# A decoder trunk on one core: output projections normed per tile, down-projections by halves of the channels, layer B's projections in one stage

### What is the reference?

```python
for layer in range(DEPTH):
    a = rmsnorm(h, p['g_mix_pre'][layer])
    # layer 0: retention + memory attention of a @ w_in_a; layer 1: forgetting attention over shared K/V
    ...
    h = h + rmsnorm(o, p['g_mix_post'][layer])          # o = concat(...) @ w_out
    f, buf = conv_ffn(rmsnorm(h, p['g_ffn_pre'][layer]), p['w_ffn_up'][layer], ...)
    h = h + rmsnorm(f, p['g_ffn_post'][layer])
# between the layers: k, v, logf = rmsnorm(h, g_kv) @ w_kv_shared; and z = rmsnorm(h, g_mix_pre[1]) @ w_in_b
# conv_ffn: u = a @ w_up; causal depthwise conv of width 3; (gelu(gate) * val) @ w_down
```

### What was edited?

- **Last tile stacked.** The ninth tile has only 64 real rows. In every projection, its lo part is put in the other 64 rows of a_hi, so that two matmuls per k do the work of three; DVE then adds the two halves of the result (`fold`). This holds for w_in_a too.
- **project_out** takes the place of `project` for both output projections. Its loop is over tiles, with all 1024 columns (4 MB of weights, split once, in SBUF). The norm of o, the residual, the pre-norm, the transposes and the split for `ffn_up` are done tile by tile beside the products. `ffn_up` finds its operand in SBUF.
- **ffn_up** loses its rows. It splits y itself (ACT y_hi, DVE y_lo) and stores two arrays, by POOL, in pieces of 512 bytes.
- **ffn_down** goes over two halves of the FFN channels; in each, over the tiles with all 1024 columns. The first half's results are kept in SBUF (`part`); in the second they are added, normed, added to h and stored. y_hi and y_lo are loaded ready. In layer A it also makes the operand of the next stage: norm without gain, eight transposes, split, store.
- **project_b** does w_kv, the gates and w_in_b in one stage from that operand, which it loads once; the gain of each norm is multiplied into the weights as they are split.
- `normalise`, `gates`, the scratch arrays o and f, and the 22 stores of zeros in setup are gone.

The order of the new stages is written out by `merge`, which runs several generators per engine in the order of the times that they yield.

```diff
 project():
+    stacked = tiles == TILES
+            def add(n):
+                dve.wait_ge(w_used, n * KD + KD)
+                need(dve, z_out, copies(n - 1, T1) if not first(n) else 0)
+                nc.vector.tensor_copy(fold[:], g.ps[NS:P, bank(T1)]).then_inc(folding, 1)
+                dve.wait_ge(folding, n + 1)
+                nc.vector.tensor_tensor(fold[:], g.ps[0:NS, bank(T1)], fold[:], ALU.add).then_inc(fold_done, 1)
...
-                        nc.tensor.matmul(o, al, w_hi[:, k], start=(k == 0), stop=False)
-                        nc.tensor.matmul(o, ah, w_hi[:, k], start=False, stop=False)
+                        if stacked and t == T1:
+                            nc.tensor.matmul(o, ah, w_hi[:, k], start=(k == 0), stop=False)
+                        else:
+                            nc.tensor.matmul(o, al, w_hi[:, k], start=(k == 0), stop=False)
+                            nc.tensor.matmul(o, ah, w_hi[:, k], start=False, stop=False)
...
+def project_out(g, a, w, src, residual, post, pre, h_out):
+    WS, K2 = 4, 2
+    XS, YS = 3, 3
+    def load_w(sp):
+        yield -29.5
+        for i, (n, j) in enumerate(PIECES):
+            need(sp, w_lo_done, K2 * (i - WS + 1))
+            sp.dma_start(raw[:, i % WS], w[n, :, j * K2:j * K2 + K2, :]).then_inc(w_in[i % WS], 16)
+            yield -29.0 + i
...
+    def pe_cat(pe):
+        for t in range(TILES):
+            yield T(t - 1) - 0.5
+            pe.wait_ge(cat_in[t % XS], 16 * (t // XS + 1))
...
+    def pe_products(pe):
+        for t in range(TILES):
+            yield T(t)
+            pe.wait_ge(cat_lo, 2 * t + 2)
+            need(pe, o_normed, t - 1)
...
+    def pe_norm(pe):
+        for t in range(TILES):
+            yield T(t + 2) - 0.2
+            r = R(t)
+            pe.wait_ge(n_done, t + 1)
...
 ffn_up():
-                    nc.vector.tensor_tensor(y[:, u], cp[:, 0], cp[:, 1], ALU.mult).then_inc(y_done, 1)
+                    nc.vector.tensor_tensor(cp[:, 0], cp[:, 0], cp[:, 1], ALU.mult).then_inc(y_done, 1)
+                    dve.wait_ge(y_hi_done, f + 1)
+                    need(dve, y_stored[u], 32 * i)
+                    nc.vector.tensor_tensor(y_lo[:, u], cp[:, 0, 0:SEQ], y_hi[:, u, 0:SEQ].bitcast(F32),
+                                            ALU.subtract).then_inc(y_lo_done, 1)
...
-                    pool.wait_ge(y_done, f + 1)
-                    pool.dma_start(at(y_t, f)[:, 0:TOK], y[:, u]).then_inc(y_stored[u].sem, 16)
+                    pool.wait_ge(y_lo_done, 2 * f + 2)
+                    for dst, src in ((yh, y_hi), (yl, y_lo)):
+                        pool.dma_start(at(dst.rearrange("t p k c -> k p t c"), f), src[:, u].bitcast(
+                            F32).rearrange("p (t c) -> p t c", c=P)).then_inc(y_stored[u].sem, 16)
...
+def ffn_down(g, yh, yl, w_down, residual, post, h_out, operand=None):
+    KH = KF // 2
+    WS = 4
+    ORDER = (0, TILES - 1) + tuple(range(1, TILES - 1))
+    items = [(p, t) for p in range(2) for t in ORDER]
+    def pe_turn(pe):
+        yield T(TILES)
+        for i, t in enumerate(ORDER if operand else ()):
+            yield T(TILES + i + 2) - 0.2
...
+def project_b(g, operand, w_f, b_f, weights, logf_out, f_out):
+    chunks = [(i, n) for i, (_, _, count, _) in enumerate(weights) for n in range(count)]
+    ORDER = (0, TILES - 1) + tuple(range(1, TILES - 1))
...
 build():
-        project(g, a, d["w_out_a"], D // NC, TILES, columns(o, TILES), rows=dict(src=tiles(cat), plain=True))
+        project_out(g, a, d["w_out_a"], tiles(cat), tiles(d["x"]), d["g_mix_post"][0], d["g_pre"][2], h1)
...
+        project_b(g, operand, d["w_f"], d["b_f"], [(d["w_kv"], d["g_pre"][4], 2 * NF // NC, d["kv"]),
+                                                  (d["w_in_b"], d["g_pre"][1], D // NC, z_b)], d["logf"], f_row)
...
-        normalise(g, None, h3, residual=(tiles(f), d["g_ffn_post"][1]), h_out=tiles(d["y"]))
```

More of the change, by code:

```diff
@@ L353, in turn @@
             last.then_inc(self.turned, 1)
[L356 to L386, removed]
 def project(g, a, w, n_chunks, tiles, outs, silu=(), rows=None):
@@ L487, in body @@
                                             ALU.subtract).then_inc(lo_done, 1)
+                if stacked and not first(n):
+                    add(n - 1)
                 if made and first(n):
@@ L494, in _ @@
                     made.dve_step(dve, i)
-            repeat(dve, n_chunks, body)
+            if silu:
+                for n in range(n_chunks):
+                    body(n)
+            else:
+                repeat(dve, n_chunks, body)
+            if stacked:
+                add(n_chunks - 1)
         @block.tensor
@@ new lines, in load_y, with y_loads @@
+    def load_y(sp):
+        yield -30.0
+        g.clear_old(sp)
+        for x, (p, t) in enumerate(items):
+            yield T(x - 1) + 0.5 if x > 1 else -28.5
+            if x >= 2:
+                need(sp, *done(x - 2))
+            sp.dma_start(y_hi[:, x % 2].bitcast(F32), yh[t, :, p * KH:(p + 1) * KH]).then_inc(y_in[x % 2], 16)
+            if t < T1:
+                sp.dma_start(y_lo[:, x % 2].bitcast(F32), yl[t, :, p * KH:(p + 1) * KH]).then_inc(y_in[x % 2], 16)
+    def y_loads(x):
+        return 16 * sum(2 if items[m][1] < T1 else 1 for m in range(x % 2, x + 1, 2))
@@ new lines, in pe_products @@
+    def pe_products(pe):
+        for x, (p, t) in enumerate(items):
+            yield T(x)
+            pe.wait_ge(y_in[x % 2], y_loads(x))
+            if x >= 3:
+                need(pe, *freed(x - 3))
+            b = 2 * (x % 3)
+            for k in range(KH):
+                if t == ORDER[0]:
+                    pe.wait_ge(w_lo_done, p * KH + k + 1)
+                hi, lo = y_hi[:, x % 2, k], y_lo[:, x % 2, k]
+                for n in range(N):
+                    o = g.ps[:, b + n]
+                    if t < T1:
+                        nc.tensor.matmul(o, lo, w_hi[:, k, n], start=(k == 0), stop=False)
+                    nc.tensor.matmul(o, hi, w_hi[:, k, n], start=(k == 0 and t == T1), stop=False)
+                    last = nc.tensor.matmul(o, hi, w_lo[:, k, n], start=False, stop=(k == KH - 1))
+                if x == TILES - 1:
+                    last.then_inc(w_used, 1)
+            if x != TILES - 1:
+                last.then_inc(z_done, 1)
@@ L1570, in _ @@
-            pe.wait_ge(zt_done, 3)
-            for t in range(TILES):
-                last = nc.tensor.transpose(g.ps[:, 0, t * H_FOX:t * H_FOX + H_FOX], zt[:, t * P:t * P + P],
-                                           g.ident[0:H_FOX, 0:H_FOX])
-            last.then_inc(z_done, 1)
-            pe.wait_ge(lf_done, 1)
-            flat = lf[:, 0:PT].rearrange("p t h -> p (t h)")
-            nc.tensor.matmul(g.ps[:, 1, 0:PT * H_FOX], g.later[:], flat, start=True, stop=True).then_inc(sums_in, 1)
@@ L1736, in page_gates @@
     g.close()
-def merge(*programs):
-    waiting = [[next(program), n, program] for n, program in enumerate(programs)]
-    while waiting:
-        soonest = min(waiting, key=lambda w: w[:2])
-        try:
-            soonest[0] = next(soonest[2])
-        except StopIteration:
-            waiting.remove(soonest)
 def attend(g, z, kv, fgt_row, mem_k, mem_v, logf, pages, cache_k, cache_v, cache_mem_kt, cache_mem_v, fg_in_dram, t_in,
```

931 lines of the change are left out of this document (663 added, 268 removed).

### What did one profiled run look like?

How to read it: one execution, slowest core, us unless ns; L and a number is a source line. 1 busy time by engine, 2 the same in 40 slices (tenths; PEclk the granted TensorE clock), 3 DMA queues, 4 the chain that set the end, 5 groups by cost and what they waited for, 6 DMA issues and landing times. The chain is left out here.

```text
span 3962.6 us, 49524 instructions
## 1 busy us (share of the span) xinstructions
PE 3263.7 (82%) x18418; PEld 2655.1 (67%) x18418; DVE 1441.0 (36%) x2425; ACT 982.7 (25%) x1900; POOL 277.1 (7%) x596
## 2 busy tenths in 40 slices
PE   6997666789999699888776777787675999996995
PEld 5885444579999678676663333333364999995884
DVE  3114532264444323150314444443124444444133
ACT  4221121242222123151402222222123222222232
POOL 0000000000000000000100000000110100110000
PEclk9996567889999899999888998888787999998997
DMA  5213314331111165251318999899735211214454
GB/s 182 91 69 98 91 42 150 125 143 65 65 65 65 65 172 158 89 223 38 124 48 284 334 316 313 303 313 316 273 120 194 75 65 65 72 53 135 125 161 171
DMA packets 273499, 580.15 MB, mean 146 GB/s; under 512 B 26337, under 2 KB 141058, under 8 KB 262578
## 3 DMA queue, kind: packets, MB, share of 16 engines
q1 hardware_dynamic: 240018, 462.09, 34.8%
q0 software_dynamic: 28128, 96.95, 6.7%
q10 hardware_dynamic: 5184, 18.88, 1.2%
HBM read 476.78 MB, written 101.05 MB: 146 GB/s over the span
## 5 line engine op out<-in xcount | busy, mean ns | idle before, releaser
L1309 PE MATMUL ps<-a_lo,ffn_up_w_hi 128*128 128x364 f32 (+1 forms) x2112 | 482.8, 332 | 19.6 <-DVE a_lo L335 19.6
L1309 PE MATMUL ps<-a_hi,ffn_up_w_hi 128*128 128x364 f32 (+1 forms) x2112 | 481.1, 331 | 0.0
L1309 PE MATMUL ps<-a_hi,ffn_up_w_lo 128*128 128x364 f32 (+1 forms) x2112 | 480.8, 331 | 0.0
L517 PE MATMUL ps<-project_w_hi,a_lo 128*128 128x512 f32 x1040 | 413.7, 398 | 28.1 <-DVE project_w_lo L486 28.1
L518 PE MATMUL ps<-project_w_hi,a_hi 128*128 128x512 f32 x1040 | 409.3, 394 | 0.0
L519 PE MATMUL ps<-project_w_lo,a_hi 128*128 128x512 f32 x1040 | 409.1, 393 | 0.0
L1309 PEld LDWEIGHTS ps<-a_lo,ffn_up_w_hi 128*128 128x128 f32 x2112 | 372.1, 190 | 21.5 <-DVE a_lo L335 21.5
L1494 PE MATMUL ps<-ffn_down_w_hi,ffn_down_y_lo 128*128 128x512 f32 x792 | 312.7, 395 | 79.3 <-DVE ffn_down_w_lo L1469 79.2
L1309 PEld LDWEIGHTS ps<-a_hi,ffn_up_w_hi 128*128 128x128 f32 x2112 | 372.1, 190 | 0.0
L1309 PEld LDWEIGHTS ps<-a_hi,ffn_up_w_lo 128*128 128x128 f32 x2112 | 371.8, 190 | 0.0
L1495 PE MATMUL ps<-ffn_down_w_hi,ffn_down_y_hi 128*128 128x512 f32 x792 | 311.5, 393 | 0.0
(11 more groups left out here) (295 smaller groups left out, 3998.9 us busy)
## 6 DMA issues: line engine op xcount, KB each, us to landing
attend_kr<-in_cache_kt SPq DMA_DIRECT2D x256, 384.0 KB, 7.1
attend_vr<-in_cache_v SPq DMA_DIRECT2D x256, 384.0 KB, 5.3
ffn_down_yr<-y_t SPq DMA_DIRECT2D x36, 1408.0 KB, 7.3
ffn_up_raw<-in_w_up SPq DMA_DIRECT2D x44, 1024.0 KB, 5.1
y_t<-ffn_up_y POOLq DMA_DIRECT2D x44, 544.0 KB, 3.0
ffn_down_raw<-in_w_down SPq DMA_DIRECT2D x44, 512.0 KB, 7.0
attend_fg<-fg SPq DMA_DIRECT2D x32, 384.0 KB
z_a<-project_z POOLq DMA_DIRECT2D x45, 256.0 KB, 2.3
```

The source lines that it names most:

```text
L517: nc.tensor.matmul(o, al, w_hi[:, k], start=(k == 0), stop=False)
L1309: last = nc.tensor.matmul(g.ps[:, 3 * x + j, 0:cn], w, m[:, k, c0:c0 + cn], start=(k == 0 and n == 0), stop=(k == KD - 1 and n == 2))
```

### What were the times without the change?

| | us |
|---|---|
| median of 3 runs | 3949.49 (3947.42 to 3955.3) |
| the profiled execution | 3964.32 |
| its span | 3962.6 |
| PE busy | 3263.7 (82%) |
| DVE, ACT, POOL busy | 1441.0, 982.7, 277.1 |

### What was expected?

PE's matmul pace, plus each stage's unoverlapped head, holes and tail, was taken as the bound. Terms -2 - 13 + 56 - 82 - 8 - 66.5 - 79 = -194.5 us gave 3769.8 profiled, median 3756; range 3722 to 3806.

### Faster or slower?

Change in run time: -4.1%.

The changed kernel takes 3793.64 us (median of 4, 3789.26 to 3800.03) beside 3952.39 us for the kernel before (4 runs, 3947.42 to 3967.09): a ratio of 0.9594, with a 95% interval of 0.9563 to 0.9624. The prediction was 3756 in a range of 3722 to 3806. The sign is right and the time lies in the range, but the gain is 159 us where the sum gave 194.5, and the time lies above 3785, the upper end that the prediction gave its own mechanism. The profiled execution of the changed kernel took 3791.31 us, its span is 3789.6.

What follows compares the result with a forecast made beforehand.

Steps and rivals of the forecast that it cites:

- rival A: project_out's norms aren't hidden behind PE's products; a tile takes 16 us, adding 48 us: 3804 us; chance 0.12.
- w_in_a: First projection: 64 matmuls dropped, 14.5 us, less 1.3 for adding the halves at the end; together -13 us.
- ffn_down: Down-projections: layer A 298 us against 306 (-8); layer B with the last norms 282.4 against 306.1 + 42.9 (-66.5).
- an item of 15 us as cover: In ffn_down, the norms of the other tiles are each covered by an item's products of 15 us.
- holes in the second halves: Sign that the prediction is wrong: PE has holes in the second halves of ffn_down; no size given.
- the ring: ffn_down's head: four weight slots, each refilled some 6 us after emptying; first item ends at 29 us, perhaps priced too low.
- project_out: Output projections: 24 + 94.1 + 14.4 + 2 + 17 = 151.5 us each against 123.7; +56 us for both.
- rival B: project_out's head is short and the clock doesn't fall: both heads 12 us shorter, restarts cheaper, 3726 us; chance 0.12.
- ffn_up: Up-projections: waiting for normed rows goes; head 11.4, tail 19, sum 560 us against 601.3; -82 us for both.
- Rival C: ffn_up is bound by the loop over POOL: at 7.4 us an issue, chunks take 28.4 us, kernel 3966; chance 0.03.
- project_b: Merged stage between the layers: 271 us against 350.1, -79 us, with head 12 and waits around the gates' chain 2.
- rival D: In project_b PE waits for each step of the gates' chain; 20 us come back, 3776; counted within the forecast's 0.68.

Runs made afterwards that it cites:

- e1: Changed kernel with the residual-row load issued behind the next item's y loads in the second half of both down-projections; 3774.76 us, ratio 0.9541 to the kernel before.
- e6: e1 plus the second item's y loaded behind nine weight pieces in both down-projections, and six weight slots for four in layer B; 3764.35 us, single run.
- e3: Changed kernel with w_in_a alone unstacked, its ninth tile doing three matmuls per k again; that stage 273.4 us, kernel 3811.03 us, single run.
- e8: Changed kernel with four more unused squarings per tile on ACT in both output projections, making the norms later; 3825.95 us, one run.
- e2: Changed kernel with the second tile of the mixer's output loaded ahead of the weights in both output projections; 3783.26 us, ratio 0.9561 to the kernel before.
- e9: Changed kernel with the edits of e1, e5 and e6, plus project_out's third tile loaded ahead of gains and residual rows; 3727.95 us, ratio 0.9427 to the kernel before.
- e4: Changed kernel with POOL storing y_hi and y_lo three times per chunk in both up-projections; 3816.45 us, single run.
- e5: Changed kernel with project_out's second tile loaded behind two weight pieces, gains and residual rows behind all eight; 3774.71 us, ratio 0.9544 to the kernel before.

### Why was the prediction right, and where it was off?

**In the range, but not by its own account.** 3794 lies above 3785. The range reached further, to 3806, only because of rival A, and rival A didn't happen. So it is luck that the range holds the time. What is right is the mechanism of the other five rows of the table, with a wrong count in w_in_a; what the sum missed is above all one cost in the two rows of `ffn_down`.

**ffn_down is the step that failed.** Layer A was put at 29 + 243.9 + 7.2 + 18 = 298. By the starts of the matmuls the first item ended at 31.7, the other 1078 matmuls took 244.3, transposes and holes among them 20.4, the tail 21.0. So 13.2 of the 19.4 us are holes (9.9 of waiting for y, most of the rest the half clock behind the longest), 2.7 the head, 3.0 the tail. Layer B: 31.5, 244.3, 11.0 of holes, 9.0, against 29, 243.9, 0 and 9.5. The prediction wrote that the norms have an item of 15 us as cover. For PE's transposes this is right. But it didn't ask what else waits for a norm: the residual load does (in layer B for the store after it), it sits in SP's queue, and the loads of y sit behind it. And the sum has half clock once per stage, where a hole brought it again. The item beside which it matters most isn't 15 us but 10, since the stacked tile comes second. I had named holes in the second halves as a sign of being wrong, but gave them no price. e1 shows this cause and its size, 26 us over the kernel. The head was 2.7 and 2.5 us over its 29, as the text feared of the ring; in layer B, e6 takes that back and more, with six slots and late y together.

**w_in_a** was a counting error: 64 matmuls dropped where there are 40, since the projection has 5 chunks of 512 columns, not 8. 40 x 0.226 = 9.0, less 1.5 for the adding: 7.5, as measured, and e3 gives it back to 0.1 us. The adding beside the products is free within that, as written.

**project_out** was right in sum, 151.5 predicted, 149.9 and 151.2 measured, in part because errors cancel: tile 0's products start 26.7 and 28.1 us in, not 24, the tail is 15.6 us, not 17, and the restart cost less than 2.0, with three products of tile 0 at half clock, 0.75. The head is set by the order of the queues that rival B denied. The bandwidth was not the reason that I gave, though. Timelines of the kernel after, SP and PE:

```profile
640.23 8.42 SPq L1249 DMA_DIRECT2D project_out_raw<-in_w_out_a  x4
...
648.69 0.43 SPq L1238 DMA_DIRECT2D project_out_rows_cat<-cat  x1
```

```profile
655.57 1.97 PE L1264 MATMUL ps<-ident,project_out_rows_cat 128*128 128x128 f32 x8 [18.75 <-DMA project_out_rows_cat<-cat]
```

6.8 MB from 631.2 to 655.5 are 280 GB/s, not 417. SP's four issues take 8.42 us because each waits for a slot of the ring (12.0 us of waits for DVE's splitting), and DVE stood 4.39 us for the gain in its timeline. 16.3 us were right as a bound of the transport and 24 as a guess of the whole.

The Trainium skill, DMA: Bandwidth & Descriptors, Specifications, states a limit of 358 GB/s for HBM and one core, as half of a stack's 716. This kernel runs on one core. This head can't tell, but the 388 GB/s over 20 us of e6, and 402 in the row of 1348 to 1351 below, lie above it, as the 417 of the earlier trace rows did.

The tiles: 12.65 us each (13.0 predicted), and the pre-norm of a tile ends 3.7 us ahead of its transposes (2 to 3 predicted), so **rival A** fell. e8 shows that beyond these 3.7 us it would have bitten. **Rival B**'s "12 us shorter" was a fair size of what the order hid: e2 alone gives 8.5 a stage, and e9 15.5.

**ffn_up**: 560 predicted, 559.8 and 559.5 measured, head 11.8 and 11.3 (11.4), tail 18.7 (19). The 46 us a stage of waiting for rows are gone. **Rival C** fell: see e4. In the steady chunk DVE and POOL run at once:

```profile
924.03 2.29 DVE L1510 TENSOR_TENSOR ffn_up_w_lo<-ffn_up_raw,ffn_up_w_hi 128x2048 fp32r<-128x2048 f32 x1 [0.34 <-ACT ffn_up_w_hi L1479]
```

```profile
924.36 1.00 POOL L1594 DMA_DIRECT2D y_hi<-ffn_up_y_hi  x1 [8.55 <-DVE ffn_up_y_hi L1541]
...
1331.64 1.00 POOL L1594 DMA_DIRECT2D y_hi<-ffn_up_y_hi  x1 [7.43 <-DVE ffn_up_y_hi L1541]
```

As the 0.53 us of the earlier trace rows had it, DVE doesn't hold the issue up: it takes 1.00 us beside DVE's subtraction of two arrays in SBUF, and 1.00 us at the stage's end, where DVE stands. The Trainium skill, SBUF — State Buffer, "SBUF: two separate sides", lets POOL's descriptors wait for DVE while an operation in a 2-port mode holds the shared ports. This subtraction costs no such wait; whether it runs in such a mode the trace doesn't say.

**project_b**: 271 predicted, 273.2 measured; the head is 13.0 us, not 12. PE waits nowhere behind it, so the chain of the gates is hidden and **rival D** fell. No stage without a matmul stands at the end any more, as the last row had. **Setup** lost 3.4 us, not 2. **The base**: the sum over the profiled span, scaled by the ratio, is sound: the changed stages lost 160 us between the profiles, the medians 159.

### What carries over to other kernels?

Read an in-order DMA queue as a list of loads with the event that each waits for, and ask of each: what stands behind it that could go now? Of the 62 us found here all but some 3, the six slots of layer B by e6, came from a load or a wait at the wrong place in a queue, and none from a faster engine. A step that has a long item as cover should be priced at the shortest item beside it. And what is moved out of the way lands in somebody else's: e5's 1.5 MB went from the weights to the third tile, and two thirds of the gain with it, until that too was put in order of use. Price a hole of PE at more than its length: the matmuls behind one ran at half clock, 1.3 us more behind 2.8 us in e5, 2.9 more behind 7.3 in `ffn_down`.

### What did the runs show of the hardware?

After a hole in a stage's head the clock fell a second time. The head of the first `ffn_down` of the kernel after, whose hole of 2.52 us (3.15 from start to start) lies between the first and the second row:

```profile
1348.00:1351.00 3.00, 2.50 (x6) 1.82 (x6) 0.00 (x0) 0.00 (x0) 0.00 (x0) 0.50 1.01 402
1354.00:1355.00 1.00, 1.00 (x5) 0.82 (x5) 0.96 (x1) 0.70 (x2) 0.00 (x0) 1.00 0.70 252
1355.50:1358.00 2.50, 2.50 (x7) 1.92 (x7) 2.35 (x2) 1.14 (x2) 0.00 (x0) 0.50 0.86 270
1359.00:1362.00 3.00, 3.00 (x15) 2.47 (x14) 1.63 (x2) 1.06 (x1) 0.00 (x0) 1.00 0.92 334
```

PE comes back from the hole at full speed (granted 1.00, 2.4 GHz), is put to half (0.50, 1.2 GHz) about 1.3 us later, when it is busy without a break, and back to full at about 1358.5. The prediction added 2.0 us for one restart per stage; here about 14 matmuls took 0.43 us for 0.227, 2.8 us, beside the holes themselves. Whether the second fall is the hole's doing or would have come without it, no run here tells.
